# The gate kept in PSUM, and another order of work on ScalarE and VectorE, in a fused decoder layer

### What does this kernel compute?

```python
h = rms_norm(x, g_mix_pre)
z = h @ w_in                                     # 1024 x 2048
y_a = pool_mixer(z[..., :gw], ...)               # gw = 256
p, gate = jnp.split(z[..., gw:3 * gw], 2, axis=-1)
g = p * jax.nn.sigmoid(gate)
c = causal_depthwise_conv(g, conv_buf, conv_w) + conv_b      # 31 taps
y_b = silu(layer_norm(c))                        # per head of 64
y_c = chunk_spatial_gating(z[..., 3 * gw:5 * gw], ...)       # u * (W_s v + b)
y_d = short_gated_conv(z[..., 5 * gw:], ...)
o = jnp.concatenate([y_a, y_b, y_c, y_d], axis=-1) @ w_out
x = x + rms_norm(o, g_mix_post)
f = rms_norm(x, g_ffn_pre)
f = jnp.square(jax.nn.relu(f @ w_up)) @ w_down   # 1024 -> 4096 -> 1024
x = x + rms_norm(f, g_ffn_post)
```

### Which lines change?

The product of the gate with r is written back to the gate's PSUM bank, the sigmoid is taken there in place, and only its product with r goes to `sig`; the bank is free after that second product. ScalarE converts chunk 5 ahead of the root, loads the sigmoid's table ahead of the copy of r, and converts chunk 6 ahead of the sigmoids and chunk 7 behind them. It converts chunks 20 and 21 behind the high part of y's tile 4, chunk 22 behind the second load of the sigmoid's table and chunk 23 behind y's tiles 2 and 3. VectorE does all remaining taps ahead of the low part of y's tile 4, and x1's low parts 0 and 1 come one step later. TensorE takes the low products of x1's tile k behind the high products of tile k + 1.

```diff
-    freed_by = {"gate": (gate_scaled, 1), ...
+    freed_by = {"gate": (sig_scaled, 1), ...
...
             hi(4)
+            hi(5)
             act.wait_ge(x_ms, 1)
             SC.activation(root[:, :], side[0][:, STAT:STAT + NBLK], ACT.Sqrt, bias=eps[:, :]).then_inc(x_root, 1)
-            hi(5)
+            SC.activation(warm_act[:, :], eps[:, :], ACT.Sigmoid)
             act.wait_ge(x_spread, 1)
             SC.activation(r_bc[:, :], side[1][:, 0:NX], ACT.Copy).then_inc(x_r_ready, 1)
-            SC.activation(warm_act[:, :], eps[:, :], ACT.Sigmoid)
+            hi(6)
             for t in range(T):
                 act.wait_ge(gate_scaled, t + 1)
-                SC.activation(sig[:, t, :], sig[:, t, :], ACT.Sigmoid).then_inc(sig_ready, 1)
-            for t in range(T):
-                hi(6 + t)
+                SC.activation(psum("gate", t)[:, 0:NX], psum("gate", t)[:, 0:NX], ACT.Sigmoid).then_inc(sig_ready, 1)
+            hi(7)
+            for t in range(T):
                 act.wait_ge(g_done, 2 * t + 2)
...
-            hi(20)
             for t in range(T):
                 act.wait_ge(pool_mm, t + 1)
                 SC.activation(y_hi[:, t, :], psum("pool", t)[:, 0:NTK], ACT.Copy, scale=col("pool_scale", t)).then_inc(ya_hi, 1)
+            act.wait_ge(yc_done, 1)
+            y_part_hi(4, psum("u", 0))
+            hi(20)
             hi(21)
-            for t in range(T):
-                act.wait_ge(yc_done, t + 1)
-                y_part_hi(4 + t, psum("u", t))
+            act.wait_ge(yc_done, 2)
+            y_part_hi(5, psum("u", 1))
...
-            hi(22)
             act.wait_ge(var_mm, T)
             SC.activation(head_root[:, :], ..., ACT.Sqrt, bias=eps[:, :]).then_inc(conv_root, 1)
             SC.activation(warm_act[:, :], eps[:, :], ACT.Sigmoid)
-            hi(23)
+            hi(22)
...
                 y_part_hi(2 + t, side[t])
+            hi(23)
             SC.activation(v_root[:, 0:1], eps[:, :], ACT.Sqrt)
...
-                DVE.tensor_tensor(sig[:, t, :], psum("gate", t)[:, 0:NX], r_bc[:, :], op=ALU.mult).then_inc(gate_scaled, 1)
+                DVE.tensor_tensor(psum("gate", t)[:, 0:NX], psum("gate", t)[:, 0:NX], r_bc[:, :], op=ALU.mult).then_inc(gate_scaled, 1)
...
-                DVE.tensor_tensor(sig[:, t, :], sig[:, t, :], r_bc[:, :], op=ALU.mult).then_inc(sig_scaled, 1)
+                DVE.tensor_tensor(sig[:, t, :], psum("gate", t)[:, 0:NX], r_bc[:, :], op=ALU.mult).then_inc(sig_scaled, 1)
...
+            taps(T * CONV_W)
             y_part_lo(4, psum("u", 0))
-            taps(T * CONV_W)
...
-            for k in range(2):
-                x1_rest(k)
             x1_scale(2, 4)
+            x1_rest(0)
             x1_add(2, 4)
+            x1_rest(1)
...
+            def first_up_lo(k):
+                pe.wait_ge(x1_lo, k + 1)
+                for i in range(FIRST_UP):
+                    last = PE.matmul(psum("up", i)[:, 0:NTK], w_hi[...], xg_lo[:, k, HC:NX], start=False, stop=k == K - 1)
...
             for k in range(K):
                 pe.wait_ge(x1_hi, k + 1)
                 for i in range(FIRST_UP):
                     for w in (w_hi, w_lo):
                         PE.matmul(psum("up", i)[:, 0:NTK], w[...], xg_hi[:, k, HC:NX], start=..., stop=False)
-                pe.wait_ge(x1_lo, k + 1)
-                for i in range(FIRST_UP):
-                    last = PE.matmul(psum("up", i)[:, 0:NTK], w_hi[...], xg_lo[:, k, HC:NX], ...)
+                if k > 0:
+                    first_up_lo(k - 1)
+            first_up_lo(K - 1)
```

More of the change, by code:

```diff
@@ L229, in build_program @@
     OUT = {item: n for n, item in enumerate(order)}
-    freed_by = {"gate": (gate_scaled, 1), "p": (g_done, 2), "v": (v_scaled, 1), "rows": (v_normed, 4), "c": (c_scaled, 1),
+    freed_by = {"gate": (sig_scaled, 1), "p": (g_done, 2), "v": (v_scaled, 1), "rows": (v_normed, 4), "c": (c_scaled, 1),
                 "h": (ch_done, 2), "short": (short_scaled, 2), "bias": (bias_ready, 1), "gating": (gate_ready, 2),
@@ L1116, in _ @@
                 wait_bank(pe, "up", c - UP0)
+            def first_up_lo(k):
+                pe.wait_ge(x1_lo, k + 1)
+                for i in range(FIRST_UP):
+                    last = PE.matmul(psum("up", i)[:, 0:NTK], w_hi[:, (UP0 + i) % NSLOT, k, :], xg_lo[:, k, HC:NX],
+                                     start=False, stop=k == K - 1)
+                    if k == K - 1:
+                        last.then_inc(chunk_done, 1)
             for k in range(K):
```

### What did one profiled run look like?

How to read it: one execution, slowest core, us unless ns; L and a number is a source line. 1 busy time by engine, 2 the same in 40 slices (tenths; PEclk the granted TensorE clock), 3 DMA queues, 4 the chain that set the end, 5 groups by cost and what they waited for, 6 DMA issues and landing times.

```text
span 302.7 us, 6537 instructions; the slowest of 8 cores (301.2 to 302.7 us)
## 1 busy us (share of the span) xinstructions
PE 285.0 (94%) x2318; PEld 281.2 (93%) x2318; DVE 176.9 (58%) x306; ACT 154.4 (51%) x269; POOL 75.7 (25%) x68
## 2 busy tenths in 40 slices
PE   8899999999999899999999999999999999999930
PEld 7799999899999799999999999999999999999920
DVE  1776999981495936996666766664354354420050
ACT  3869459537581636995655656544435345310010
POOL 2438976899870320000000000000000000000030
PEclk9999999999999999999999999999999999999965
DMA  6999981649879203999576576598666661000016
GB/s 169 281 326 274 335 268 19 136 76 300 201 208 272 64 0 84 235 253 276 182 187 180 168 203 187 150 226 222 183 177 167 209 163 37 2 1 0 2 39 102
DMA packets 31519, 49.68 MB, mean 164 GB/s; under 512 B 3576, under 2 KB 27648, under 8 KB 28800
## 3 DMA queue, kind: packets, MB, share of 16 engines
q1 hardware_dynamic: 31216, 49.01, 59.3%
q10 hardware_dynamic: 272, 0.27, 0.8%
HBM read 48.11 MB, written 1.17 MB: 163 GB/s over the span
## 4 chain that ended last, share of the span: by engine, by line
PE 75%; DVE 9%; issue 6%; ACT 3%; DMA 2%; DVEq 0%; SPq 0%; ACTq 0%
PE banks L910 23%; PE banks L912 23%; PE banks L911 23%; DVE side L628 4%; DMA first_sb<-first 2%; PE banks L1121 2%; PE side L941 1%; PE side L950 1%; ACT v_n L513 1%; PE banks L1125 1%; DVE banks L890 1%; DVE w_lo L640 1%; ACT xg_hi L572 1%; ACT w_hi L468 0%; PE banks L962 0%
## 5 line engine op out<-in xcount | busy, mean ns | idle before, releaser
L910 PE MATMUL banks<-xg_hi,w_hi 128*128 128x260 f32 (+3 forms) x360 | 103.7, 288 | 1.7 <-DVE w_lo L640 1.3
L912 PE MATMUL banks<-xg_hi,w_lo 128*128 128x260 f32 (+3 forms) x360 | 102.9, 286 | 0.0
L911 PE MATMUL banks<-xg_lo,w_hi 128*128 128x260 f32 (+3 forms) x360 | 102.6, 285 | 0.0
L912 PE MATMUL banks<-u_hi,w_lo 128*128 128x260 f32 x256 | 72.3, 283 | 0.0
L910 PE MATMUL banks<-u_hi,w_hi 128*128 128x260 f32 x256 | 72.3, 282 | 0.0
L911 PE MATMUL banks<-u_lo,w_hi 128*128 128x260 f32 x256 | 72.1, 282 | 0.0
L910 PEld LDWEIGHTS banks<-xg_hi,w_hi 128*128 128x128 f32 x360 | 68.2, 189 | 2.9 <-issue 2.9
L911 PEld LDWEIGHTS banks<-xg_lo,w_hi 128*128 128x128 f32 x360 | 68.3, 190 | 0.0
L912 PEld LDWEIGHTS banks<-xg_hi,w_lo 128*128 128x128 f32 x360 | 67.9, 189 | 0.0
L468 ACT ACTIVATE w_hi<-first_sb 128x1024 fp32r<-128x1024 f32 x40 | 42.0, 1054 | 20.6 <-PE banks L912 19.8
L468 ACT ACTIVATE w_hi<-raw 128x1024 fp32r<-128x1024 f32 x40 | 41.9, 1052 | 19.2 <-PE banks L912 19.2
(11 more groups left out here) (159 smaller groups left out, 357.2 us busy)
## 6 DMA issues: line engine op xcount, KB each, us to landing
first_sb<-w SPq DMA_DIRECT2D x20, 1024.0 KB, 7.3
raw<-w SPq DMA_DIRECT2D x19, 1024.0 KB, 6.3
first_sb<-first SPq DMA_DIRECT2D x7, 401.0 KB, 8.7
raw_early<-w SPq DMA_DIRECT2D x2, 1024.0 KB, 12.0
raw<-w SPq DMA_DIRECT2D x2, 512.0 KB, 12.2
y<-xsq SPq DMA_DIRECT2D x2, 260.0 KB, 4.6
first_sb<-first SPq DMA_DIRECT2D x1, 328.0 KB, 3.1
y<-xsq SPq DMA_DIRECT2D x2, 130.0 KB, 6.5
```

The costliest lines, as they stand in the source:

```text
L910: PE.matmul(out, a_hi, b_hi, start=first, stop=False)
L911: PE.matmul(out, a_hi, b_lo, start=False, stop=False)
L912: return PE.matmul(out, a_lo, b_hi, start=False, stop=last)
```

### How fast was the old version?

| | before |
|---|---|
| time, median of 3 runs | 304.45 us |
| the profiled execution's own time | 304.33 us |
| its span, slowest core (core 4) | 302.7 us |
| spans of the 8 cores | 301.2 to 302.7 us |
| mean granted TensorE clock of the cores | 0.978 to 0.987 |
| PE busy | 285.0 us (94%) |
| DVE busy | 176.9 us (58%) |
| ACT busy | 154.4 us (51%) |
| POOL busy | 75.7 us (25%) |
| DMA | 49.68 MB, mean 164 GB/s |

### What was predicted before the run?

TensorE, busy 94% of the span, was taken to bound the kernel. Chunk 6's 0.4, the last tap's 0.3 and x1's 0.4 summed to 1.1 us off 304.45 us: forecast 303.4 us, range 302.7 to 304.4.

### What happened to the run time?

Run time went down by 0.68%.

The changed kernel takes 302.22 us (median of 4 runs, 302.06 to 302.27), the kernel before beside it 304.3 us: a ratio of 0.9932 with a 95% interval of 0.9914 to 0.9950, so 2.1 us faster (1.5 to 2.6). Executions in which the cores of a die showed a lower granted clock and a longer span are left out of every time and ratio here.

What follows compares the result with a forecast made beforehand.

Steps and rivals of the forecast that it cites:

- x1: Scale and add for tiles 2 and 3 behind one low part; x1_hi of tile 2 about 0.8 us earlier, net 0.4 us.
- the gain cannot exceed about 2.2 us: Ceiling from TensorE's listed waits: 1.5 us at the first up-projection, 0.4 us on GpSimd's low part, 0.3 us on VectorE's last tap.
- The gate, counted as nothing: Keeping the gate in PSUM frees its bank later, but the c chunk wanting it comes much later; counted as nothing.
- Chunk 6 earlier: ScalarE converts chunk 6 ahead of both sigmoids, about 2 us earlier; GpSimd's subtraction follows earlier and TensorE's 0.4 us wait goes.
- The taps earlier: VectorE's last taps, ahead of tile 4's low part, end about 1.1 us earlier; TensorE's 0.3 us wait goes.
- The path to slower: Chunk 5's half transfer lands too late; its 1.05 us conversion pushes the root and TensorE's spread, about 305.4 us; slower 0.08.

### Why was the prediction right in its direction and wrong in its size?

**The main cause.** TensorE bounds the kernel (94% busy before and after), and the change shortens four holdups in its way: the wait for GpSimd's low part of weight chunk 6, the wait for VectorE's last tap of the long convolution, the wait for the high parts of x1 (the sum at the residual), and the time that VectorE and GpSimd lost to each other over operands in SBUF. On a core whose weights land in time this comes to 1.84 us, against 2.1 us measured. ScalarE's opening order (chunks 5 to 7 and the sigmoid's table) put back alone cost 0.50 us; the last taps put back behind the low part of y's tile 4, together with the conversions of chunks 20 to 23, 0.45 us and 0.07 us behind it; x1's order put back on VectorE and TensorE 0.50 us; and the gate alone moved to PSUM in the kernel before gave 0.27 us. Together that is 1.79 us. These shares are read from stretches between starts of TensorE's instructions. The whole times are too scattered to show them: with one of the three orders put back the kernel took 0.9910 to 0.9927 of the time before, the changed kernel 0.9932.

**The step that failed.** The forecast's sum took 0.4 us for the wait on chunk 6's low part, 0.3 us for the last tap and 0.4 us for x1, the first two straight from the list of waits, and put the gate in PSUM at nothing. By the starts of matmuls they were worth 0.64, 0.52 and 0.50 us, with the gate's 0.28 us inside the first, and another 0.15 us came at GpSimd's pooled tile, which the forecast did not have. The forecast also held that the gain cannot exceed about 2.2 us, the sum of the listed waits; that 1.84 us stayed below this does not bear it out, as the listed waits were too small.

**The gate, counted as nothing: wrong.** The forecast looked only at when the bank comes free. In truth VectorE's product of the sigmoid with r had both operands in SBUF, and so had GpSimd's subtractions beside it. With the gate alone moved to PSUM the product fell from 0.71 to 0.46 us, GpSimd's pair of subtractions from 5.01 to 4.77 us, and TensorE reached the conv norm 0.27 us earlier. And the other parts need it: with everything else changed and the gate back in SBUF the two products took 2.42 and 2.03 us and TensorE lost at least 3.4 us up to the conv norm. That kernel's 306.81 and 305.85 us are no faster, beyond the scatter, than the 306.13 to 307.20 us of the kernel before on the same chip. So that the forecast had the direction right was in part luck: it hung on a move that the forecast counted as nothing. With r then read from PSUM, and the gate still in SBUF, the products took 0.46 and 0.45 us again and the loss was gone. The trace had announced it, by the same product in two durations on core 4 of the kernel before:

```profile
25.44 0.71 DVE L665 TENSOR_TENSOR sig<-sig,r_bc 128x290 f32<-128x290 f32 x1 [0.96 <-ACT sig L489]
...
26.70 0.45 DVE L665 TENSOR_TENSOR sig<-sig,r_bc 128x290 f32<-128x290 f32 x1
```

**Chunk 6 earlier: right, with its price too low.** The forecast had chunk 6 converted about 2 us earlier and the listed wait of 0.4 us gone. It came 2.1 us earlier (from 4.94 us after the first mean square to 2.80) and the wait went. But a listed wait is not the whole loss. In the kernel before, TensorE's timeline at that wait reads:

```profile
28.87 0.29 PE L911 MATMUL banks<-xg_lo,w_hi 128*128 128x260 f32 x1
29.00 0.28 PE L912 MATMUL banks<-xg_hi,w_lo 128*128 128x260 f32 x1
29.68 0.36 PE L910 MATMUL banks<-xg_hi,w_hi 128*128 128x262 f32 x1 [0.40 <-POOL w_lo L296]
29.87 0.28 PE L911 MATMUL banks<-xg_lo,w_hi 128*128 128x262 f32 x1
29.99 0.29 PE L912 MATMUL banks<-xg_hi,w_lo 128*128 128x262 f32 x1
```

Starts are 0.12 to 0.13 us apart when matmuls follow one another; here one is 0.68 us after the last and the next 0.19 us after it. The loss is about 0.62 us, where the list counts 0.40 from the modelled end of the last matmul. Of the 0.64 us gained up to the first matmul on the v rows, 0.28 came with the gate alone, so 0.35 to 0.36 is the opening order's. Its other 0.15 us lies at the first two matmuls on GpSimd's pooled tile: they started 0.19 and 0.29 us after the matmul ahead of them in the kernel before and 0.12 and 0.21 us in the changed one. What held them is open.

**The taps earlier: right, also priced low.** The last taps were to end 1.1 us earlier by their place ahead of the low part of y's tile 4. They end 1.96 us earlier after the first mean square: the first of them starts 0.80 us sooner, because the gate was ready sooner, and with the old place of the taps and of chunks 20 to 23 put back the last one ended 1.13 us later. The listed 0.3 us was worth 0.52 us: 0.45 to the conv norm and 0.07 behind it, both lost again in that run. As it put both back at once, how much of this is the taps' place, and how much the later conversions, is open.

**x1: right, and its price a little low.** The high part of x1's tile 2 was to come 0.8 us earlier and TensorE to keep 0.4 us of it, owing one group of low matmuls. It came 0.81 us earlier (5.46 to 4.65 us after the second norm's spread), and the stretch from there to x1's mean square is 0.50 us shorter; with x1's order put back it was 13.80 us again, as before.

**The path to slower: absent from the changed kernel's trace, and real.** The forecast feared that the second half of chunk 5 lands too late for ScalarE's gap and that its conversion on ScalarE then pushes the root of the first norm. In the changed kernel's profiled execution it landed in time: on core 4 the conversion began at 20.04 us after waiting 0.65 us for it, and the root still waited 0.40 us for TensorE. In the profiled executions of the four variants that kept the new opening order the weights came too late on 11 of 32 cores. There the root started as soon as the conversion let it and the spread of the first norm came 0.1 to 0.6 us late, against the 1 us or so that the forecast had priced. ScalarE's timeline of core 2 in the run that read r from PSUM shows it:

```profile
20.50 1.06 ACT L468 ACTIVATE w_hi<-raw 128x1024 fp32r<-128x1024 f32 x1 [1.40 <-DMA raw<-w]
21.46 0.24 ACT L483 ACTIVATE root<-side,eps 128x3 f32<-128x3 f32 x1
```

**What was not looked for.** The order now waits for weights in other places. With the old order two of eight cores of the profiled execution, where chunk 20's weights came late, reached the conv norm 0.5 and 1.2 us late. With the new one three cores were 0.6 to 1.3 us late there, and on all three TensorE waited for GpSimd's pooled tile, 0.4 to 1.0 us. On these three, and on no other core, ScalarE had waited 0.68 to 1.32 us for the weights of chunk 6, now ahead of the sigmoids; with the old opening order no core waited for the pooled tile. ScalarE's timeline of core 5, the latest, shows the wait:

```profile
24.90 1.06 ACT L468 ACTIVATE w_hi<-raw 128x1024 fp32r<-128x1024 f32 x1 [1.32 <-DMA raw<-w]
25.86 0.69 ACT L490 ACTIVATE banks<-banks 128x290 f32<-128x290 f32 x2
```

**Where the rest of the 2.1 us lies.** The late landings of the two kernels cancel in the mean: averaged over the eight cores, the stretch from the first to the last mean square fell by 1.84 us too, from 266.73 to 264.89 us. The mean span fell by 2.08 us, and the remainder is outside the changed stretches: the first mean square came 0.25 us later, and what follows that of the last norm took 13.79 and not 14.28 us. This tail took 12.8 to 15.7 us from core to core in the kernel before, and the change does not touch it. On the slowest core of each trace it outweighs the change: of the 2.25 us between their spans 0.58 us is in the changed stretches, as the changed kernel's slowest core had waited for chunk 6's weights, and 1.70 us in the tail. How late weights and tails fall over many executions is open.

### What carries over to other kernels?

Look for the same operation with two durations in one profile: here the longer one (0.71 against 0.45 us) had been held up, and what ran beside it on GpSimd showed by what. Before moving GpSimd's work earlier, check which VectorE operations will then run beside it with two SBUF operands; reading one of the two from PSUM brought the product back from 2.42 to 0.46 us. Price a wait of TensorE by the starts of its matmuls around it and not by the listed idle time alone, which came out about 0.2 us short for two waits here. And before pulling a conversion forward, look at when its weights land on every core, not on one.

### What did the runs show of the hardware?

A VectorE product of two SBUF operands, begun while GpSimd subtracts one SBUF tile from another, ended only after GpSimd's operation: 0.32 us after it with the new order and the gate in SBUF (30.92 against 30.60 us), and again 0.32 us after it in the kernel before (26.15 us, against 25.83 us for GpSimd's square of r). The other way GpSimd is slowed: in the kernel before a product from 26.70 to 27.15 us was under way when the subtractions began at 26.77, and the first of them took 2.65 us and not 2.41, the pair 5.01 us and not 4.77. With one operand in PSUM neither was slowed, 0.46 and 4.78 us side by side.

The Trainium skill, in "SBUF — State Buffer", section "Who interferes with whom", states that a VectorE instruction with two SBUF inputs contends with a GpSimd instruction that reads SBUF, calls the port pair that they share an exclusive lock, and has the order of issue decide who blocks. For the product behind the subtraction the traces agree: 2.42 us and not 0.46, ended only after it. For the subtraction behind the product they agree in direction, but it lost 0.24 us where 0.38 us of the product were left, less than a full block would give.
